# Squares of a norm summed between the last two tiles, the last two by one-column products

### What is the reference?

```python
def _rms_norm(t):
    tf = t.astype(f32)
    return (tf * lax.rsqrt(jnp.mean(tf * tf, axis=-1, keepdims=True) + EPS)).astype(t.dtype)

def _modulate(h, shift, scale):
    return _rms_norm(h) * (1.0 + scale) + shift
```

```python
def _apply_rope(t, cos, sin):
    x1, x2 = t[..., 0::2], t[..., 1::2]
    cs = cos[None, :, None, :].astype(t.dtype)
    sn = sin[None, :, None, :].astype(t.dtype)
    return jnp.stack([x1 * cs - x2 * sn, x1 * sn + x2 * cs], axis=-1).reshape(t.shape)
```

### What was edited?

Four things change in the text:

1. `project` adds one step per output tile, and calls `finish` for a tile before the next tile's step. Between the last tile's products and the one before them it has all squares summed that lay there when the projection began (`sum_squares(squares)`).
2. Only six of the eight squares are summed through rows, and the bank is copied out (`rstd_sums`) as soon as the sixth is summed.
3. `rstd` adds squares 6 and 7 by products with one column of ones, behind those of the copied rows, in the same accumulation.
4. `rstd_steps` is cut in two (`root_steps`), for the other norms as before.

```diff
     def add_square(self, k, n, source=None, ready=None):
         if not self.squares:
             self.square_bank, self.square_freed = self.banks.take()
-            self.square_count = 0
+            self.square_count, self.total = 0, None
...
         self.squares.append((sq, e, n))
-        if self.square_count < len(self.squares) - 2:
-            self.sum_square()
-
-    def sum_square(self):
-        sq, e, n = self.squares[self.square_count]
-        self.add_squares(self.square_bank, self.square_count, KD, sq, n, e, self.square_freed)
-        self.square_count += 1
-        return ("summed", e)
+        self.sum_squares(len(self.squares) - 2)
+
+    def sum_squares(self, many):
+
+        while self.square_count < min(many, KD - 2):
+            sq, e, n = self.squares[self.square_count]
+            m = self.add_squares(self.square_bank, self.square_count, KD - 2, sq, n, e, self.square_freed)
+            self.square_count += 1
+            if self.square_count == KD - 2:
+                sums, freed = self.temps.take()
+                self.total = (next(self.ids), sums)
+                self.add("rstd_sums", id=self.total[0], out=sums[:, 0:n], bank=self.square_bank[:, 0:n], ready=m, freed=freed)
+                self.banks.give(self.square_bank, ("rstd_sums", self.total[0]))
...
     def h_rstd(self, n):
-        while self.square_count < KD:
-            m = self.sum_square()
+        self.sum_squares(KD)
+        e, sums = self.total
+        last = self.squares[KD - 2:]
         self.squares = []
-        return self.drain(self.rstd_steps(self.square_bank, KD, n, D, m))
+        return self.drain(self.root_steps(e, sums, 4 * 32, n, D, last))
...
-        self.add("project", chunk=chunk, hi=hi.rearrange("p (k n) -> p k n", k=ktiles),
-                 lo=lo.rearrange("p (k n) -> p k n", k=ktiles), n=n, sources=[sources(k) for k in range(ktiles)],
-                 ready=ready or [START] * ktiles, banks=banks, first=first, last=last, done=done)
-        self.done_with(i, done[-1])
-        if last:
-            for t, (bank, _) in enumerate(banks):
-                finish(t, bank, done[t])
+        hi, lo = (x.rearrange("p (k n) -> p k n", k=ktiles) for x in (hi, lo))
+        squares = len(self.squares)
+        for t, bank in enumerate(banks):
+            c = slice(t * P, (t + 1) * P)
+            self.add("project", chunk=chunk, hi=hi[:, :, c], lo=lo[:, :, c], n=n, sources=[sources(k) for k in range(ktiles)],
+                     ready=ready or [START] * ktiles, banks=[bank], first=first, last=last, done=[done[t]])
+            if t == len(banks) - 1:
+                self.done_with(i, done[t])
+            if last:
+                self.sum_squares(squares)
+                finish(t, bank[0], done[t])
         return banks
...
-    def rstd(id, sums, rows, tiles, total, freed, **_):
+    def rstd(id, sums, rows, tiles, total, freed, last, **_):
         pe.wait_ge(*at("rstd_sums", id))
         pe.wait_ge(*at(*freed))
         for tt in range(tiles):
-            m = mm(total[:, tt:tt + 1], sums[0:rows, tt * P:(tt + 1) * P], mat("sum_groups")[0:rows, 0:1], True, True)
+            m = mm(total[:, tt:tt + 1], sums[0:rows, tt * P:(tt + 1) * P], mat("sum_groups")[0:rows, 0:1], tt == 0, not last)
+        for j, (sq, square) in enumerate(last):
+            pe.wait_ge(*at("square", square))
+            for tt in range(tiles):
+                m = mm(total[:, tt:tt + 1], sq[:, tt * P:(tt + 1) * P], ones[:, 0:1], False, j == len(last) - 1)
         m.then_inc(*up("rstd_total", id))
```

More of the change, by code:

```diff
@@ L205, in __init__ @@
         self.side, self.side_open = [], None
-        self.squares = []
+        self.squares, self.square_count = [], 0
         self.h_ready = [START] * KD
@@ L386, in add_squares @@
         self.temps.give(sq, ("summed", e))
+        return ("summed", e)
     def h_rstd(self, n):
-        while self.square_count < KD:
-            m = self.sum_square()
+        self.sum_squares(KD)
+        e, sums = self.total
+        last = self.squares[KD - 2:]
         self.squares = []
-        return self.drain(self.rstd_steps(self.square_bank, KD, n, D, m))
+        return self.drain(self.root_steps(e, sums, 4 * 32, n, D, last))
     def rstd_steps(self, bank, many, n, width, ready):
         e = next(self.ids)
-        rows, tiles = 32 * min(many, 4), n // P
+        rows = 32 * min(many, 4)
         sums, freed = self.temps.take()
@@ L400, in rstd_steps, with root_steps @@
         yield
+        return (yield from self.root_steps(e, sums, rows, n, width, []))
+    def root_steps(self, e, sums, rows, n, width, last):
+        tiles = n // P
         total, freed = self.banks.take()
@@ L403, in rstd_steps @@
         self.add("rstd", id=e, sums=sums, rows=rows, tiles=tiles, total=total, freed=freed, inv=col[:, 0:tiles],
-                 col_freed=col_freed, width=width)
+                 col_freed=col_freed, width=width, last=[(sq, m) for sq, m, _ in last])
         self.temps.give(sums, ("rstd_total", e))
+        for sq, _, _ in last:
+            self.temps.give(sq, ("rstd_total", e))
         self.banks.give(total, ("rstd_root", e))
```

### Where does the old version spend its time?

One profiled execution on the slowest core, in us unless ns is written; L12 is line 12 of the kernel. 1 busy time (PEld: TensorE's weight loads), 2 busy tenths in 40 slices (PEclk: granted clock), 3 DMA queues, 4 the chain that ended last, 5 costly groups with the idle time before them and its releaser, 6 DMA issues.

```text
span 2604.5 us, 35355 instructions
## 1 busy us (share of the span) xinstructions
PE 2459.0 (94%) x14874; PEld 2003.8 (77%) x14874; DVE 1161.2 (45%) x1954; ACT 983.0 (38%) x1545; POOL 227.5 (9%) x82
## 2 busy tenths in 40 slices
PE   7999999999889999999999999989989978988997
PEld 4777777887657778877777877479978856777997
DVE  3322334345654233334323335835554486633664
ACT  4222223334333222223212223644444644654543
POOL 0000000001000000000000003020003562123000
PEclk8999999999989999999999999989999988998998
DMA  7445443224424442224445232025542201113452
GB/s 272 179 163 202 184 152 107 97 80 170 153 101 158 177 170 101 69 87 167 167 181 202 107 114 100 23 98 172 187 143 102 84 1 50 49 50 112 160 195 84
DMA packets 53072, 336.62 MB, mean 129 GB/s; under 512 B 5681, under 2 KB 7729, under 8 KB 21041
## 3 DMA queue, kind: packets, MB, share of 16 engines
q1 hardware_dynamic: 52912, 334.35, 35.8%
HBM read 333.28 MB, written 1.05 MB: 128 GB/s over the span
## 4 chain that ended last, share of the span: by engine, by line
PE 86%; DVE 7%; ACT 4%; issue 3%; DMA 0%; DVEq 0%; SPq 0%; POOL 0%; ACTq 0%
PE bank L1472 84%; PE bank L1481 2%; DVE temp L1988 1%; DVE column L2261 1%; ACT w_hi L1801 1%; DVE w_lo L2000 0%; DMA h<-tokens 0%; DVE temp L2277 0%; DVE l_q L2252 0%; DVE h L1988 0%; DVE temp L2248 0%; ACT y_hi L1844 0%; DVE e_short L2219 0%; ACT temp L1819 0%; DVE temp L2376 0%
## 5 line engine op out<-in xcount | busy, mean ns | idle before, releaser
L1472 PE MATMUL bank<-n_hi,w_hi 128*128 128x512 f32 (+1 forms) x2312 | 819.7, 355 | 30.5 <-DVE w_lo L2000 11.1
L1472 PE MATMUL bank<-n_hi,w_lo 128*128 128x512 f32 (+1 forms) x2312 | 808.9, 350 | 0.0
L1472 PE MATMUL bank<-n_lo,w_hi 128*128 128x512 f32 (+1 forms) x2312 | 808.6, 350 | 0.0
L2000 DVE TENSOR_TENSOR w_lo<-raw,w_hi 128x2048 fp32r<-128x2048 f32 (+3 forms) x205 | 411.5, 2010 | 659.6 <-ACT w_hi L1801 659.5
L1801 ACT ACTIVATE w_hi<-raw 128x2048 fp32r<-128x2048 f32 (+3 forms) x251 | 419.8, 1675 | 571.3 <-DMA raw<-ffn_in 253.6
L1472 PEld LDWEIGHTS bank<-n_hi,w_hi 128*128 128x128 f32 x2312 | 445.1, 193 | 93.7 <-issue 22.1
L1472 PEld LDWEIGHTS bank<-n_hi,w_lo 128*128 128x128 f32 x2312 | 444.3, 192 | 56.1
L1472 PEld LDWEIGHTS bank<-n_lo,w_hi 128*128 128x128 f32 x2312 | 445.4, 193 | 52.4
L2428 POOL TENSOR_TENSOR w_lo<-raw,w_hi 128x2048 fp32r<-128x2048 f32 (+2 forms) x46 | 179.9, 3913 | 2114.2 <-ACT w_hi L1801 2114.2
L1472 PE MATMUL bank<-a_hi,w_hi 128*128 128x512 f32 (+1 forms) x880 | 308.2, 350 | 0.0
L1472 PE MATMUL bank<-a_hi,w_lo 128*128 128x512 f32 (+1 forms) x880 | 305.3, 347 | 0.0
(11 more groups left out here) (334 smaller groups left out, 2450.0 us busy)
## 6 DMA issues: line engine op xcount, KB each, us to landing
raw<-ffn_in SPq DMA_DIRECT2D x88, 1024.0 KB, 6.9
raw<-ada SPq DMA_DIRECT2D x72, 1024.0 KB, 4.9
raw<-ffn_out SPq DMA_DIRECT2D x32, 768.0 KB, 5.0
raw<-mod SPq DMA_DIRECT2D x24, 1024.0 KB, 4.9
raw<-up SPq DMA_DIRECT2D x22, 1024.0 KB, 4.8
raw<-ffn_out SPq DMA_DIRECT2D x32, 640.0 KB, 4.3
raw<-even_in SPq DMA_DIRECT2D x12, 1024.0 KB, 4.9
raw<-mix_out SPq DMA_DIRECT2D x8, 1024.0 KB, 4.7
```

Of the source, the lines that this page charges most:

```text
L1472: return pe.e.matmul(out, lhs, rhs, start=start, stop=stop, skip_group_check=True)
L2000: tt_(out, raw, hi.bitcast(F32), ALU.subtract).then_inc(*up("w_lo", i))
```

### How fast was the old version?

| | us |
|---|---|
| median of 3 runs | 2607.32 |
| lowest, highest | 2606.67, 2611.72 |
| the profiled execution, its own time | 2606.33 |
| its span in the profile | 2604.5 |
| PE busy | 2459.0 (94%) |
| PE weight loads busy | 2003.8 (77%) |
| DVE busy | 1161.2 (45%) |
| ACT busy | 983.0 (38%) |
| mean granted PE clock | 0.971 |

### What did the forecast say?

One PE stream was taken to bound the kernel. On the profiled 2606.33 us, -0.4 (norms), +6.7 (rotary stops) and +1.4 (clock) summed to +7.7, so 2614.0 us; range 2607.5 to 2620.0.

### What happened to the run time?

The edit hardly moved the run time (+0.27%).

| | before | changed |
|---|---|---|
| median of 20 runs, us | 2606.98 | 2613.77 |
| lowest, highest | 2603.07, 2611.90 | 2609.25, 2619.74 |
| the profiled execution | 2606.33 | 2609.72 |
| its span | 2604.5 | 2607.9 |

The ratio is 1.0027, 95% interval 1.0020 to 1.0033: 6.8 us slower, between 5.2 and 8.6. The forecast was 2614.0, +7.7 on the profiled execution. The profiled execution of the change is the second shortest of its 20 runs, 4.1 under their median, so the two profiles differ by 3.4 only. The spread of the 20 goes loosely with the granted clock of the whole run: it was 0.971 in the two shortest (2609.25, 2609.72), and 0.966 and 0.967 in the two longest (2619.42, 2619.74).

What follows compares the result with a forecast made beforehand.

Steps and rivals of the forecast that it cites:

- rotary stops: Five odd-mixer projections: each rotary product waits for ACT's copy, next tile queued behind; 4 of 1.17, 2.0 in key, +6.7 uncovered.
- eight norms behind a projection: Norms 2 to 7, 9 and 11: moved pair of sums and one-column products for the last two squares, together -2.7.
- norms 1, 8, 10: No product to move a pair behind; PE waits for ACT's copy with all one-column passes behind it: +1.0, +1.0, +0.3.
- clock elsewhere, the rest: Products behind norms: nothing if clock falls stay, upper bound 2.8 if norm 4 falls as norm 2 does; middle +1.4.
- The moved pair: Sums of squares 4 and 5 between the last two tiles' products lose their cover: 1.18 at 512 tokens, 0.75 at 256.
- Norms 2, 4 and 5: 512-wide norms with a modulation row's turn first: root at P + 4.9 (P: projection's last product), where it was; 0.
- turn and switch about 0.7: Norms with a turn: estimated PE time for turn and switch ahead of the first 16 one-column passes, about 0.7.
- Norms 6, 7, 9 and 11: 256-wide norms: 6, 9 and 11 save 1.10 and lose 0.75, -0.35 each; 7, where DVE is late, -1.1.
- Cheaper passes in a long run: Rival: one-column passes in all norms at 0.08 each when 24 stand in a row, saving 6.2, so 2607.8; chance 0.12.
- the sum by the figure of the Trainium skill: One-column passes: with about 81 ns per load and product instead of 0.121, the total would be about +1.5, not +7.7.
- The clock falls more: Rival: norms 4 and 5 both start their products at 0.50, at 2.8 each instead of +1.4: 2618.2; chance 0.18.
- The clock kept by shorter waits: Rival: first products after norms 2, 6, 8 and 10 keep clock 1.00, four times 2.8 back: 2601.4; chance 0.05.

Runs made afterwards that it cites:

- run 5: The changed kernel with rotary products behind both tiles again and all eight squares of every norm through rows, only the pair's move left: 2610.11 us, 1.0018 to before.
- run 3: The changed kernel with norms 1, 8 and 10 summing all eight squares by rows as before: 2610.47 us, ratio 1.0007 to the kernel before.
- run 4: The changed kernel with rotary products behind both tiles again and norms 1, 8 and 10 by rows: 2599.78 us, ratio 0.9974 to the kernel before.
- run 7: The changed kernel with unread products of constants in PE's waits of norms 7 and 8: 2614.78 us, a single execution; norm 8's passes took 3.91.
- run 1: The changed kernel with finish after both tiles again where no squares lie ready, so rotary products stand behind both: 2607.88 us, ratio 1.0001 to before.

### Why was the prediction right, and where it was not?

The sign and the range were right, and so was the largest term, the rotary stops, in its mechanism. That the total came within 0.3 us of the median is luck: two other terms were wrong by 2 and 4 us in opposite directions, and in the profiled execution, on which the sum was made, the change came out 3.4 over and not 7.7. By terms, in the profiled execution:

| term | forecast | shown |
|---|---|---|
| eight norms behind a projection | -2.7 | -4.6 |
| norms 1, 8, 10 | +2.3 | +1.1, +4.1, +1.3 |
| rotary stops | +6.7 | +6.0 |
| clock elsewhere, the rest | +1.4 | -4.5 here; -1.1 against the medians |

The second column is from lags: at the root of a norm less the lag just ahead of its last tiles (for norms 1, 8 and 10: at the first square, at norm 7's root, at norm 9's root). The rest is 3.4, the difference of the profiles, or 6.8, that of the medians, less the rows above.

- *The moved pair* costs 1.18 and 0.75 as read from the earlier trace rows; shown by run 5 and by the change's own rows. What was not seen is that it is no price of two sums: it is the same for one and for four.
- *Norms 2, 4 and 5: 0.* They gained 0.46 each (0.62 to 0.16 at norm 2). The step that failed is "turn and switch about 0.7": the turn's loads start with the last product (444.38) and the one-column loads 0.34 later, with no stop. The stop stands where PE goes to loads of 32 columns (1.64 around the pair), and the change took these out of this place. For the same reason norm 3 gained 0.9, not 0.6.
- *Norms 6, 7, 9 and 11*: -0.4, -1.1, -0.4, -0.4, as forecast (-0.35, -1.1, -0.35, -0.35).
- *Norms 1, 8, 10.* For norm 8 two steps failed. "ACT makes all eight squares and then copies" left out a wait: the copy (1946.94) came 0.96 after the last square, because PE's sums ended late, with 0.50 granted over them. And "PE waits for the copy with all 24 passes behind it", at 0.121 a pass, is the price at the full clock; at 0.50 they took 5.19. The term's own sum is 0.8 and not 1.0 (1942.77 + 0.65 + 2.9 + 0.15 is 1946.47, against 1945.64); with 0.96 and 2.3 more it makes 4.1, as shown. The clock had fallen in the kernel before too, but was back over the last sums and the eight passes; in the change it stayed down. Two stretches of the kernel before (the first sums, the last sums), then the sums in the change:

```profile
1938.80:1942.10 3.30, 2.92 (x10) 1.08 (x12) 2.50 (x8) 3.30 (x7) 0.00 (x0) 0.50 0.00 0
1942.20:1944.50 2.30, 1.67 (x9) 0.27 (x4) 0.00 (x0) 1.16 (x3) 0.00 (x0) 1.00 0.00 0
...
1942.39:1946.94 4.55, 4.51 (x12) 1.08 (x12) 2.11 (x7) 3.59 (x7) 0.00 (x0) 0.50 0.00 0
```

In run 3, with all eight squares through rows, it was back for norm 8's passes too (1.00 from 1949.62 to 1950.67). Why it stayed down in the change is not shown. In norm 10 the twelve passes took 1.2 more. Runs 3 and 4 bear the three norms out in time, run 7 in the pass price. Norm 1's number is right (+1.1), but in part by luck: there too the copy waited for the sums (ACT idle for 0.94 ahead of it), which the term left out; but it was taken from norm 8, and in the kernel before norm 1's copy had waited longer than norm 8's (1.78 against 1.14), which made up for it.

- *Rotary stops.* Four of 1.15, forecast 1.17. In the key projection 1.45, not 2.0: the row at 1585.78 was read as the second product of tile 1, and is the second of tile 0's last three, which wait for DVE. "Nothing covers these 6.7" held (runs 1, 3 and 4) but for 0.45: DVE's turn of the first tile of the last projection had stood behind both tiles and now lies under the second's products.
- *The clock.* Norm 4 fell as in the upper bound (the lag grew by 2.1 in its first products). Other stretches came back to the full clock: the attention's start (-1.6), and products some 25 us behind norm 10, whose order on PE is that of before (the lag fell by 2.6). There the kernel before, the change and run 5 have:

```profile
2409.80:2416.60 6.80, 5.86 (x27) 5.86 (x28) 4.87 (x6) 3.78 (x6) 0.00 (x0) 0.50 0.47 157
...
2415.40:2422.20 6.80, 4.59 (x38) 4.59 (x39) 5.72 (x6) 5.18 (x6) 0.00 (x0) 1.00 0.45 154
...
2417.40:2424.20 6.80, 5.89 (x49) 5.89 (x50) 5.69 (x8) 3.87 (x6) 0.00 (x0) 1.00 0.44 157
```

In these runs the place where the clock falls moved with the program, also where no instruction had changed, so a term for it belongs into the range more than into the sum.

- *The rivals.* Cheaper passes in a long run: 24 in a row took 0.120 each in norm 1 (granted clock 0.95) and 0.115 in norm 2, so no. With it falls the sum by the figure of the Trainium skill, "TensorE: Matmul & The Clock Gate", section "Back-to-back issue gap": its 81 ns are for 128 columns streamed, and no run here shows them for one. The clock falls more: norm 4 started its products at 0.52 and norm 5 at 0.50, but norm 5 had 0.50 in the kernel before as well, a stretch that the prediction did not count, and cost only 0.9 more. The clock kept by shorter waits (the faster rival): behind norms 2, 8 and 10 the products still ran at 0.50 to 0.62, behind norm 6 at 0.82.

### What carries over to other kernels?

Splitting a step so that something can go between its halves moves everything that was behind the whole of it: list each caller's PE work that now waits for an engine with the other half queued behind it (here 6.0 us, in a change that came out 6.8 slower). Price a short operation at the clock of the place where it will stand (here 24 passes took 2.87 us at 0.95 and 5.19 at 0.50). Where PE stops to switch the shape of its loads, gather what needs that shape at one place: one sum or four, the stop was 1.64 to 1.65 us.

### What did the runs show of the hardware that was not expected?

- Sums of one, two and four squares between products, each sum with 32 columns of its own, took the same stop: 1.64, 1.64 and 1.65 us at 512 tokens. The Trainium skill, "TensorEngine Tiling (Array Packing)", section "Tiling Modes", says that changing the tiling mode drains the engine and that tiles of 32 columns run side by side; both agree with these rows, and together they make a stop priced by the place, not by the count.
- A change from products to loads of 128 columns with one column to stream made no stop (from the last product's start at 444.38 to the first such load at 444.72 there are 0.34 us, with one turn's two loads between).
- A pass of that kind took 0.120 us at a granted clock of 0.95 and 0.216 to 0.219 at 0.50.
- Products that nobody reads, put into waits, raised the granted clock of the first products behind norms 2, 4 and 8 from 0.50 to 0.98 and 1.00, and the mean of the profiled run from 0.971 to 0.980.
